# Streaming-encoder trunk with product-key experts: order of the expert gathers, of VectorE's routing and gate phases, and the size of the dense ring

### Which function is being tuned?

```python
def peer(h, w_q, sub_keys, u, v):
    ...
    q = (ht @ w_q).reshape(t, PEER_HEADS, 2, PEER_HALF)
    sub_scores = jnp.einsum('thpd,hpkd->thpk', q, sub_keys)
    s_top, i_top = lax.top_k(sub_scores, PEER_TOPK)
    cand_s = (s_top[:, :, 0, :, None] + s_top[:, :, 1, None, :]).reshape(...)
    cand_i = (i_top[:, :, 0, :, None] * PEER_N_KEYS + i_top[:, :, 1, None, :]).reshape(...)
    best_s, best_pos = lax.top_k(cand_s, PEER_TOPK)
    expert_idx = jnp.take_along_axis(cand_i, best_pos, axis=-1)
    gates = jax.nn.softmax(best_s, axis=-1)
    # per token, over its 128 selected experts:
    act = jax.nn.gelu(jnp.einsum('td,ted->te', xb, u[ib]))
    return jnp.einsum('te,ted->td', gb * act, v[ib])
```

### What was edited?

- The gathers of a layer come tile by tile: U of tile 0, V of tile 0, U of tile 1, V of tile 1 (before: U, U, V, V). `take(L, n)` is the n-th of 512 takes in that order.
- Window 0's gate phase starts after 128 takes in layer 0 and 104 in layer 1 (before: 136), window 1's after 352 and 340 (before: 320).
- In layer 1 only the dense tiles are routed ahead of window 0, a piece after every take; tile 1's 12 pieces go beside the first 12 takes after it. Its softmax is a part of its own. Layer 0 routes all three tiles first, as before.
- The dense ring has three chunks in place of four; the freed rows hold tile 1's scores, so each copy of scores by ScalarE is two instructions. Routing scratch moves to other rows.

```diff
-DSLOTS = 4
+DSLOTS = 3
 ROUTED = (2, 3, 1)
-SC_FREE = ((24, 1), (28, 2), (20, 3))
-FIRST_ORDER = (*range(0, 20), *range(24, 32), *range(20, 24))
+SC_FREE = {24: 1, 28: 2}
+FIRST_ORDER = tuple(range(32))
 PIECES = 12
-G0_AT = 8
-G1_AT = 64
+G0_AT = (128, 104)
+ROUTE_FIRST = (True, False)
+G1_AT = (352, 340)
+PLACE = (1, 0, 2, 3)
...
+        sc1 = rows[:, 5:7, :]...
-                 rows[:, 3:5, :].rearrange("p a b -> p (a b)"), rows[:, 5:7, :].rearrange("p a b -> p (a b)")]
+                 rows[:, 3:5, :].rearrange("p a b -> p (a b)")]
-        in_rest = Scratch(hs[:, 2:NT, :].rearrange("p a b -> p (a b)"), 2)
+        in_rest = Scratch(rows[:, 1:3, :].rearrange("p a b -> p (a b)"), 2)
...
-                    if i == 2:
+                    if pos_first(L, i) % DSLOTS == 2 and i < DSLOTS:
                         sp.wait_ge(s_done[L], 2 * LISTS)
                         sp.wait_ge(n_h[f"ffn{L}"], NT)
                     stream_u(L, pos_first(L, i), n)
...
             def experts(L):
-                for s in range(SLOTS):
-                    dot(L, 0, s)
-                    if s % 2 and s // 2 < len(ROUTED) * PIECES:
-                        route_piece(L, s // 2)
+                before = len(ROUTED) * PIECES if ROUTE_FIRST[L] else 2 * PIECES
+                parts = 2 if ROUTE_FIRST[L] else 1
+                for n in range(G0_AT[L]):
+                    take(L, n)
+                    if ROUTE_FIRST[L]:
+                        if n % 2 and n // 2 < before:
+                            route_piece(L, n // 2)
+                    elif n < before:
+                        route_piece(L, n)
...
-                gate_weights(L)
-                for s in range(G0_AT // 2):
-                    dot(L, 1, s)
-                gate_weights_end(L)
-                for s in range(G0_AT // 2, G0_AT):
-                    dot(L, 1, s)
+                    if n == G0_AT[L] - 8:
+                        for part in range(parts):
+                            gate_weights(L, part)
+                    if n == G0_AT[L] - 4:
+                        for part in range(parts):
+                            gate_weights_end(L, part)
                 dve.wait_ge(sel_ok, DENSE * (L + 1))
-                window_gates(L, 0, lambda u: dot(L, 1, G0_AT + u))
-                for s in range(G0_AT + UNITS_G, SLOTS):
-                    dot(L, 1, s)
-                begin_adds(L, 0)
-                for s in range(G1_AT):
-                    add(L, 0, s)
+                to = G0_AT[L] + UNITS_G if ROUTE_FIRST[L] else SLOTS
+                window_gates(L, 0, lambda u: take(L, G0_AT[L] + u) if G0_AT[L] + u < to else None)
+                for n in range(to, G1_AT[L]):
+                    take(L, n)
+                    i = n - to
+                    if not ROUTE_FIRST[L]:
+                        if i < PIECES:
+                            route_piece(L, 2 * PIECES + i)
+                        if i == PIECES:
+                            gate_weights(L, 1)
+                        if n == G1_AT[L] - 1:
+                            gate_weights_end(L, 1)
                 dve.wait_ge(at_ok, PAIRS * (L + 1))
-                window_gates(L, 1, lambda u: add(L, 0, G1_AT + u))
-                for s in range(G1_AT + UNITS_G, SLOTS):
-                    add(L, 0, s)
-                end_adds(L, 0)
-                begin_adds(L, 1)
-                for s in range(SLOTS):
-                    add(L, 1, s)
-                end_adds(L, 1)
+                window_gates(L, 1, lambda u: take(L, G1_AT[L] + u))
+                for n in range(G1_AT[L] + UNITS_G, 2 * PER_TILE):
+                    take(L, n)
                 end_dense(L)
```

More of the change, by code:

```diff
@@ L164, in bass_trunk @@
         sc = scf.rearrange("p (t l k) -> p t l k", t=NT, l=LISTS)
+        sc1 = rows[:, 5:7, :].rearrange("p a b -> p (a b)").rearrange("p (l k) -> p l k", l=LISTS)
         sB = rows[:, 7, :].rearrange("p (k t) -> p k t", k=KB)
@@ L365, in _ @@
             dense(0, C_DENSE0)
-            for n in range(W_PAIRS - 2, W_PAIRS):
-                d_done(sp, pos_last(0, n) - 2)
+            for n in range(W_PAIRS - DSLOTS, W_PAIRS):
+                d_done(sp, pos_last(0, n))
             weights(C_DENSE0, N_CHUNKS)
@@ L642, in selected_T @@
                 pe.wait_ge(at_ok, PAIRS * L + W_PAIRS)
-                pe.wait_ge(gates_ok, L + 1)
+                pe.wait_ge(gates_ok, 2 * L + 1)
                 for d in range(DENSE):
@@ L646, in selected_T @@
                         pe.transpose(ps[d][:, c * P:(c + 1) * P], dsel[:, d, c, :], ident)
-                    mm = pe.transpose(ps[d][:, 2 * P:3 * P], gates[:, GATHERED + d, :], ident)
+                    mm = pe.transpose(ps[d][:, 2 * P:3 * P], gates[:, PLACE[GATHERED + d], :], ident)
                     mm.then_inc(sel_mm, 1)
@@ L796, in score_piece @@
                     act.wait_ge(s_done[L], j - 2)
-                    act.activation(sc[:, rest:rest + n // P, 4 * i + c - 3, :],
-                                   ps[2 + (c - 3) % 2][:, 0:n].rearrange("p (t k) -> p t k", k=P),
-                                   ACT.Copy).then_inc(s_out[L], 1)
+                    s_ps = ps[2 + (c - 3) % 2]
+                    if rest:
+                        act.activation(sc1[:, bass.ds(4 * i + (c - 3), 1), :].squeeze(1), s_ps[:, 0:P], ACT.Copy)
+                        act.activation(sc[:, 2:NT, 4 * i + c - 3, :], s_ps[:, P:n].rearrange("p (t k) -> p t k", k=P),
+                                       ACT.Copy).then_inc(s_out[L], 1)
+                    else:
+                        act.activation(sc[:, 0, 4 * i + c - 3, :], s_ps[:, 0:n], ACT.Copy).then_inc(s_out[L], 1)
             def first_scores(L):
@@ L833, in dense_acts, with soft @@
                 d_done(act, p)
[L834 to L837, removed]
+                if i < W_PAIRS and n in SC_FREE:
+                    act.wait_ge(lists_ok[L], SC_FREE[n])
                 act.activation(act_s[:, 2 * n:2 * n + 2, :], ps[(PAIRS * L + i) % 4].rearrange("p (b t) -> p b t", b=2),
                                ACT.Gelu_apprx_tanh).then_inc(at_ok, 1)
-            def soft(L):
-                act.wait_ge(r_d, L + 1)
-                act.activation(gates[:], gates[:], ACT.Exp).then_inc(r_e, 1)
+            def soft(L, part):
+                act.wait_ge(r_d, 2 * L + part + 1)
+                g = gates[:, 1 - part:(NT, 1)[part], :]
+                act.activation(g, g, ACT.Exp).then_inc(r_e, 1)
             def selected(L):
@@ L868, in gelus @@
             def gelus(L, t):
-                act.wait_ge(g_used, 2 * PER_TILE * L + SLOTS * (t + 1))
+                act.wait_ge(g_used, PER_TILE * (2 * L + t) + SLOTS)
                 act.activation(dots[:, t, :], dots[:, t, :], ACT.Gelu_apprx_tanh).then_inc(act_ok, 1)
@@ L876, in dense_experts @@
                     dense_acts(L, i, n, pos_first(L, i))
-                soft(L)
+                soft(L, 0)
+                if ROUTE_FIRST[L]:
+                    soft(L, 1)
                 if L == 0:
@@ L881, in dense_experts @@
                 selected(L)
+                if G0_AT[L] == SLOTS:
+                    gelus(L, 0)
                 second_hot(L, 0)
-                gelus(L, 0)
+                if G0_AT[L] < SLOTS:
+                    gelus(L, 0)
                 for n in range(W_PAIRS):
                     dense_acts(L, W_PAIRS + n, n, pos_mid_u(L, n))
+                if not ROUTE_FIRST[L]:
+                    soft(L, 1)
+                second_hot(L, 1)
                 gelus(L, 1)
-                second_hot(L, 1)
             def forget():
@@ L1171, in route_lists @@
                     dve.wait_ge(s_out[L], g * i + (g + (LISTS if t else 0)))
-                me(dve.tensor_copy(stage, sc[:, t, bass.ds(g * i, g), :]))
+                me(dve.tensor_copy(stage, sc1[:, g * i:g * i + g, :] if t == 1 else sc[:, t, bass.ds(g * i, g), :]))
                 top16([stage[:, l, :] for l in range(g)], tv4, ti4)
@@ L1191, in route_heads @@
                 top16([r.candf[:, l, :] for l in range(g)], bv4, bp4.rearrange("p (l k) -> p l k", l=g))
-                me(dve.tensor_copy(bs[:, t, hh, :], bv4))
+                me(dve.tensor_copy(bs[:, PLACE[t], hh, :], bv4))
                 me(dve.tensor_scalar(ra4, bp4, 4, None, ALU.logical_shift_right))
@@ L1210, in route_heads, with gate_weights, gate_weights_end @@
                                              ALU.add).then_inc((idx_ok, idx1_ok)[t][L], 1)
[L1212 to L1224, removed]
+            def gate_weights(L, part):
+                lo, hi = 1 - part, (NT, 1)[part]
+                flat = bs[:, lo:hi].rearrange("p t h k -> p (t h) k")
+                g = gates[:, lo:hi, :].rearrange("p t (h k) -> p (t h) k", h=PH)
+                dve.tensor_tensor(g, flat, flat[:, :, 0:1].to_broadcast([P, (hi - lo) * PH, TOPK]),
+                                  ALU.subtract).then_inc(r_d, 1)
+            def gate_weights_end(L, part):
+                lo, hi = 1 - part, (NT, 1)[part]
```

(73 more changed lines are left out.)

### What did one profiled run look like?

The page is one execution under the profiler, slowest core; times in us unless marked ns, Lnnn a source line. Parts: engine busy times, 40 slices in busy tenths (PEclk is TensorE's granted clock), DMA queues, the critical chain, the costliest instruction groups (busy, mean ns, idle before and its releaser), DMA issues.

```text
span 3837.8 us, 36548 instructions
## 1 busy us (share of the span) xinstructions
PE 3330.3 (87%) x12604; PEld 2382.4 (62%) x12604; DVE 2288.1 (60%) x5076; ACT 775.4 (20%) x1943; POOL 1215.8 (32%) x1028
## 2 busy tenths in 40 slices
PE   7998887898999999999369977999339999999991
PEld 6448566787966666944155567688338666678440
DVE  0216489962966612976742327399999666049668
ACT  1001100002910002900022321110048000047000
POOL 0000123361256610256600000123462656003565
PEclk9999998998599999599789979999755999975996
DMA  8125378895499964499911114487684999545997
GB/s 321 55 99 186 132 270 300 302 412 211 138 347 411 411 262 146 138 384 409 411 44 65 44 55 175 143 297 279 236 300 145 401 412 411 207 139 157 410 409 309
DMA packets 222808, 957.81 MB, mean 250 GB/s; under 512 B 23474, under 2 KB 23730, under 8 KB 189106
## 3 DMA queue, kind: packets, MB, share of 16 engines
q0 software_dynamic: 147456, 536.94, 37.9%
q1 hardware_dynamic: 72224, 404.78, 28.0%
q10 hardware_dynamic: 2962, 13.99, 0.9%
HBM read 953.44 MB, written 2.16 MB: 249 GB/s over the span
## 4 chain that ended last, share of the span: by engine, by line
PE 56%; DMA 14%; DVE 13%; ACT 8%; POOL 5%; issue 4%; DVEq 0%; SPq 0%; ACTq 0%; POOLq 0%
PE psum L623 17%; PE psum L633 12%; DMA big<-in_v,idx 9%; PE psum L660 6%; POOL big L1521 5%; PE psum L471 5%; PE psum L437 4%; ACT rows L860 4%; DMA wring<-in_wstream 4%; PE psum L383 3%; PE psum L545 2%; ACT rows L864 2%; DVE big L1289 2%; DVE hs L1273 2%; DVE hs L1270 1%
## 5 line engine op out<-in xcount | busy, mean ns | idle before, releaser
L1521 POOL DMA_INDIRECT big<-in_u,idx x512 | 621.3, 1213 | 1810.9 <-DVE dots L1289 942.8
L1521 POOL DMA_INDIRECT big<-in_v,idx x512 | 594.3, 1161 | 777.7 <-DVE hs L1299 678.2
L1299 DVE SCALAR_TENSOR_TENSOR hs<-big,dots,hs 128x1024 f32<-128x1024 f32 x512 | 652.9, 1284 | 236.3 <-DMA big<-in_v,idx 235.2
L1289 DVE CUSTOM_DVE_ANT_0 big<-big,hs 128x1024 f32<-128x1024 f32 x512 | 617.5, 1223 | 186.5 <-DMA big<-in_u,idx 179.3
L660 PE MATMUL psum<-rows 128*128 128x64 f32 x2048 | 465.2, 422 | 42.2 <-ACT rows L864 28.3
L660 PEld LDWEIGHTS psum<-rows 128*128 128x128 f32 x2048 | 445.2, 330 | 63.0 <-issue 63.0
L623 PE MATMUL psum<-hT,wring 128*128 128x256 f32 x2048 | 453.2, 381 | 10.3 <-DMA wring<-in_d 10.3
L633 PE MATMUL psum<-wring,big 128*128 128x512 f32 x1024 | 456.7, 602 | 3.1 <-DVE big L1348 3.1
L623 PE MATMUL psum<-hT,rows 128*128 128x256 f32 x2048 | 449.9, 379 | 0.0
L633 PE MATMUL psum<-rows,big 128*128 128x512 f32 x1024 | 447.3, 592 | 0.0
L623 PEld LDWEIGHTS psum<-hT,wring 128*128 128x128 f32 x2048 | 391.2, 191 | 78.2 <-issue 26.2
(11 more groups left out here) (157 smaller groups left out, 2470.3 us busy)
## 6 DMA issues: line engine op xcount, KB each, us to landing
wring<-in_wstream SPq DMA_DIRECT2D x116, 1024.0 KB, 4.9
wring<-in_d SPq DMA_DIRECT2D x64, 1024.0 KB, 7.9
rows<-in_d SPq DMA_DIRECT2D x64, 1024.0 KB, 8.0
wring<-in_v SPq DMA_DIRECT2D x64, 1024.0 KB, 9.3
rows<-in_v SPq DMA_DIRECT2D x64, 1024.0 KB, 9.3
big<-in_wfirst SPq DMA_DIRECT2D x8, 1024.0 KB, 22.3
big<-in_u,idx POOLq DMA_INDIRECT x512, 7.3
big<-in_v,idx POOLq DMA_INDIRECT x512, 13.7
```

The source lines that it names most:

```text
L1289: dve.tensor_tensor_reduce(buf, buf, hs[:, t, :], 1.0, 0.0, ALU.mult, ALU.add, dots[:, t, s:s + 1]).then_inc(g_used, 1)
L1299: dve.scalar_tensor_tensor(total, ring[:, q % RING, :], dots[:, t, s:s + 1], total, ALU.mult, ALU.add).then_inc(g_used, 1)
L1521: pool.indirect_dma_start(ring[:, q % RING, :], None, table, bass.IndirectOffsetOnAxis(ap=idx[:, t, s:s + 1], axis=0)).then_inc(g_got[q % ...
```

### How long did it take before?

| | |
|---|---|
| median of three runs | 3838.79 us (3834.35 to 3841.69) |
| the profiled execution | 3839.92 us, span 3837.8 us |
| TensorE / VectorE / GpSimd / ScalarE busy | 3330.3 / 2288.1 / 1215.8 / 775.4 us |
| TensorE's longest wait for the gates (L646, which waits for L1228) | 114.9 us, of 119.5 us in the two layers |
| gate products of window 0 in layer 1, on the chain of waits | first at 2842.81 us, last ends at 2964.8 us |
| last add of a gathered row, layer 0 / layer 1, on the chain | ends at 1927.59 / 3812.68 us |
| software queue (gathers) / hardware queue q1 | 536.94 MB / 404.78 MB |

### Did it help?

The kernel now needs 2.6% less time.

The changed kernel takes 3741.03 us, median of four runs (3734.07 to 3744.3); the kernel before 3839.49 us, likewise of four. The ratio is 0.9739, 95% interval 0.9723 to 0.9754: 98 us saved, faster. The profiled execution took 3744.3 us, its span is 3742.4 us.

The account below looks back on a forecast made before the run. Both layers were taken as bound by TensorE's dense work and the tail of VectorE's adds behind it. Savings of 41 us (layer 0) and 64 us (layer 1) sum to 105 us, so 3734 us, 8 in 10 between 3700 and 3772.

Parts of the forecast that it names:

- 32 more takes of layer 0 go into the idle stretch, and the tail is 41 us shorter: Layer 0 ahead of window 1: 32 takes needing 64 us fit VectorE's 140 us idle; tail 32 x 1.28 = 41 us shorter.
- Layer 1's gates come 62 us earlier: Layer 1 ahead of window 0: with tile 1's 12 pieces (some 71 us) and 32 dots moved, gates 62 us earlier.
- VectorE's path then becomes the longer one, and TensorE waits some 25 us at window 1, whose start is 38 us earlier: Layer 1 up to window 1: VectorE needs about 480 us against TensorE's 444; TensorE waits some 25 us, start 38 us earlier.
- 20 more takes ahead of window 1 save 26 us of layer 1's tail: Layer 1's tail behind window 1: 20 fewer takes there save 26 us.
- The ring of three stalls nothing, and the split score copies cost nothing: Dense stream: the ring leaves 13.8 us for a landing of 9.3 us median, no stall; split score copies, nothing.
- the way to 3849 us: Dense parts: chunks often land after 13.8 us, 0.6 us lost on each of 192, 115 us; chance of slower 0.05.

### Why was the prediction right, and where its terms were off?

I predicted 3734 us with 3700 to 3772 as the range, faster by more than 0.2%; the kernel takes 3741.03 us. It rested on one step for layer 0 (41 us) and three for layer 1 (64 us). The profiles show 33 and 62. That layer 1 comes so near is partly luck: its terms missed by 5 to 10 us each, and the misses cancel.

The main cause of the gain: work that VectorE had to do behind TensorE's last sums, or ahead of its gates, went into a stretch of 140 us per layer in which VectorE and the gathers stood idle while TensorE ran the dense products. A take costs 1.28 us in the tail, where VectorE sets the pace, and nothing where VectorE would wait. VectorE's idle stretch fell from 141.6 to 64.6 us in layer 0 and from 141.5 us to none in layer 1, the tails behind TensorE's last sums from 66.7 to 28.6 and from 54.0 to 33.0 us, and TensorE's wait for the gates of layer 1 from 114.9 to 40.3 us. With both gate phases put back and the rest of the change kept, the kernel took 3847.06 us: nothing of the gain was left.

- *32 more takes of layer 0 go into the idle stretch, and the tail is 41 us shorter.* The mechanism is right. With those 32 takes alone put back the kernel took 3786.44 us, 45 us more, and VectorE's idle wait doubled from 65 to 131 us. The size was off by 8 us. From the kernel before to the one after, the tail behind TensorE's last sums went from 66.7 to 28.6 us, 38 us: VectorE stood idle for 11 us of it in place of 7 (28.57 less 17.61, and 66.68 less 59.82). The next stage's first two chunks of weights are now issued behind TensorE's last sums and come in among the gathers; with the ring of three alone, where they do so too, VectorE stood idle for 11.6 us. Window 0's products began 3.0 us later, for a reason that I had not looked at: ScalarE's GELU of tile 0's dots, a table load ahead of it, now stands ahead of the one-hots (the first fence below, of the kernel before, has no such step). From there to TensorE's last sums it took 0.7 us longer, and from the last add to layer 1's last query product 1.2 us, which is within that stretch's scatter (559.2 to 566.2 us in the eight profiles). 38 - 3 - 2 is 33.

```profile
939.71 1.13 ACT L849 ACTIVATE hT<-psum 128x384 f32<-128x384 f32 x2 [2.89 <-PE psum L647]
940.87 2.45 ACT L860 ACTIVATE rows<-kc,hT 128x128 f32<-128x128 f32 x8
```

```profile
939.39 1.13 ACT L855 ACTIVATE hT<-psum 128x384 f32<-128x384 f32 x2 [2.38 <-PE psum L650]
942.61 1.28 ACT L877 ACT_TABLE_LOAD   x1 [2.08 <-DVE dots L1302]
943.90 0.31 ACT L877 ACTIVATE dots<-dots 128x128 f32<-128x128 f32 x1
944.12 2.43 ACT L866 ACTIVATE rows<-kc,hT 128x128 f32<-128x128 f32 x8
```

The second fence is the same place of the kernel after: 2.08 us for the last dots, 1.28 us of load and 0.31 us of GELU, so the one-hots start at 944.12 us in place of 940.87. The Trainium skill ("ScalarE: Activation LUTs", What ACT_TABLE_LOAD costs) puts the load itself at about 1283 ns; the trace agrees, 1.28 us.

- *Layer 1's gates come 62 us earlier.* They came 71 us earlier, measured from layer 1's last query product, 9 us more than forecast. TensorE's wait fell by 74.6 us; 4.4 us of that only moved to the first chunk.
- *VectorE's path then becomes the longer one, and TensorE waits some 25 us at window 1, whose start is 38 us earlier.* The mechanism is right. It waits 35.2 us, where it had waited 5.1 before; the last product of window 1 ends 41 us earlier. 75 us less waiting for the gates did not make 75 us. Three kernels show the two paths. With all tiles routed first again layer 1's dense part took 1281 us, with window 0 back at 128 takes 1287 us, against 1283.5 with both moves made; only with both put back did it take 1316 us. So of the two moves that bring the gates forward either gives its 29 to 35 us and the second gives nothing: what it wins at the gates is lost at window 1.
- *20 more takes ahead of window 1 save 26 us of layer 1's tail.* This term came out 5 us too large. Between the kernel that had window 1 after 340 takes and the one that had it after 320, with nothing else different in layer 1, lie 26.1 us, 23.5 of them in the tail. In the changed kernel as a whole the tail behind TensorE's last sums is 33.0 us, where it was 54.0 (I had read 47): 21 us, with 25 adds begun in it in place of 42, 17 fewer and not 20. Three gathers fewer were issued beside TensorE's sums (113 in place of 116).
- *The ring of three stalls nothing, and the split score copies cost nothing.* With the ring alone changed the kernel took 3849.37 us, 1.0009 times the kernel before as timed beside it (0.9992 to 1.0027). TensorE never waited for a chunk inside the dense stretches, so the way to 3849 us that I named, 0.6 us lost a chunk, did not open. "Stalls nothing" was too strong by one place, the first chunk in layer 1: it takes the slot that waits for the scores' end, and TensorE waits 7.2 us for it in place of 2.8. No run isolates the split copies. In layer 1 TensorE waits 0.5 us for a score copy, where it waited 0.4. VectorE's first lists wait for the copies in both kernels (38.3 us in all from 2400 us on, after the change), and what the split adds to that is not shown.

The parts of layer 1, each the difference of two profiles: the ring +5.6 us, the gathers' order with 8 takes fewer ahead of window 0 -9.2, window 1 after 340 takes -26.1, either of the two moves ahead of the gates -28.5 to -34.7 (both: -32.3). They add up to -62.0. Of the ring's 5.6 us 4.8 are the wait for the first chunk.

What stays open: with window 1 at 320 takes, the order tile by tile, with window 0 after 128 takes, costs layer 0 some 5 us beyond the ring's 2. 3.4 us of it are the later start of window 0, behind the GELU told above. The tail is 7.4 us longer (76.2 us, with the ring alone 68.8), and 5.6 us came back elsewhere, 4.0 of them behind the last add. In the kernels with window 1 of layer 0 at 320 takes, 32 dots of tile 1, their GELU and the clearing of the sums come behind window 1, and 108 or 109 gathers are issued beside TensorE's sums in place of 112 to 114. That the one causes the other is argued, not shown; no run takes the GELU away, and it can't be all: in layer 1 of the kernel with both phases put back 32 dots stand behind window 1 too, and 113 gathers were issued there, against 114 with the ring alone. In the changed kernel the dots of layer 0 end with window 1, and 113 gathers are issued there.

### What carries over to other kernels?

Look for an engine's longest wait and its longest debt in the same loop: here VectorE waited 140 us ahead of a phase and owed 54 to 67 us behind it, and moving the phase by 32 steps of the program paid back about one add each (38 us for 32). When a wait is shortened by giving another engine less to do ahead of it, add up what that engine still has to do before the next meeting point: a second move that shortens the same wait was worth nothing here, once that sum was the longer path.

### What did the runs show of the hardware?

The DMA engines carried 405 to 413 GB/s in the changed kernel's windows of layer 0 in which dense chunks and gathers ran together throughout, and 396 GB/s from window 1 to TensorE's last sums in layer 1. Beside gathers from a ring of eight buffers the dense stream kept its 1 MB in each 6.95 us (32 chunks in 222.4 us), so that TensorE had no wait for a chunk; only the gathers slowed, to 2.0 us each (113 in the same 222.4 us), where the tail takes one in 1.28 us. With the ring of chunks at four (the kernel before) and at three that was the same. The Trainium skill ("DMA: Bandwidth & Descriptors", Queues, rings and completion order) says that each engine of the DMA goes round the queues that have work, a packet at a time; that the smaller stream, by these figures some 151 GB/s of the whole, keeps its rate agrees with it. No run here changes the two streams' shares to test it.

The front of the kernel, ahead of the first dense product, took from 705.0 to 721.3 us in the eight profiles, and the shortest and the longest are of kernels whose fronts are the same program. A difference of ten microseconds between two executions is therefore read from the stretch that the edit touches, not from the span: the profile with window 0 of layer 1 back at 128 takes has a span 13.8 us longer than the changed kernel's, of which 10.0 us are this front.
